# Bias and sample rows of a projection: from thin TensorE products to sums over blocks on the other engines

### What does this kernel compute?

```python
h = rmsnorm(x, g_norm1) * (1 + sc1) + sh1
proj = h @ w_in
```

### What does the change do?

The bias row is now built on all engines but TensorE: VectorE multiplies each block of `kw_raw` by the shift of its partition and adds the eight blocks up in `bias`; ScalarE scales the blocks by the sample's values (in place but for the first), and GpSimd adds them up in `sums_s`. One product per row and window with a matrix of ones then sums over the partitions and puts the row on all of them. The thin products, their evictions and the row selectors are gone; the products with ones stand at other tiles and take turns in two banks. Evictions of tiles 6 to 13, which overwrite `kw_raw`, wait for the sums. Tile 3's load is issued in two parts, the larger one earlier, and two sample columns of the conditioning come before its `x_lo`. Column sums and finishes of tiles are spread anew.

```diff
-COLS_AT = {7: 3, 8: 3, 9: 3, 10: 2, 11: 2, 12: 2, 13: 2}
+COLS_AT = {8: 3, 9: 3, 10: 3, 11: 3, 12: 3, 13: 2}
+FINISH_AT = {8: 2, 9: 2, 10: 2, 11: 2, 12: 3, 13: 2}
...
-TURNS = [("m", 0), ("x", 0)] + [(kind, n) for n in range(1, N_BIAS) for kind in "ms"]
-THIN_AT = {(3, 4): 0, (5, 5): 1, (6, 1): 2, (6, 5): 3}
-TURN_AT = {(3, 6): 0, (4, 1): 1, (5, 7): 2, (6, 1): 3, (6, 3): 4, (6, 5): 5, (6, 7): 6, (7, 1): 7}
+TURNS = [("m", 0), ("x", 0)] + [(kind, n) for kind in "ms" for n in range(1, N_BIAS)]
+THIN_AT = {(3, 4): 0}
+SCALED_AT = {6: (0, 1), 7: (2, 3), 8: (4, 5), 9: (6, 7)}
+TURN_AT = {(3, 6): 0, (4, 1): 1, (7, 1): 2, (7, 3): 3, (8, 0): 4, (11, 1): 5, (11, 3): 6, (12, 3): 7}
...
-OWN_ROW_AT = 12
+OWN_ROW_AT = 13
...
# SyncE: tile 3's load
+            k1 = X_PARTS[-1][0]
+            sp.wait_ge(*split_of("x_lo", 1, k1 - 1))
+            sp.dma_start(xp(3)[0][:, 0:k1, :], xT[3, :, 0:k1, :]).then_inc(x3_in[0], 16)
             sp.wait_ge(*split_of("x_lo", 1))
-            for t in (3, 4):
-                sp.dma_start(xp(t)[0][:, :, :], xT[t]).then_inc(xp_in(t)[0], 16)
+            sp.dma_start(xp(3)[0][:, k1:KT, :], xT[3, :, k1:KT, :]).then_inc(xp_in(3)[0], 16)
+            sp.dma_start(xp(4)[0][:, :, :], xT[4]).then_inc(xp_in(4)[0], 16)
...
# GpSimd
+            def sample_add(k):
+
+                pool.wait_ge(sem("scaled"), k + 1)
+                if k > 1:
+                    pool.wait_ge(sem("sums_s"), k - 1)
+                pool.tensor_tensor(sums_s[:, :], sums_s[:, :], kw_raw[:, k, :], ALU.add).then_inc(sem("sums_s"), 1)
 
             for t in range(NP):
                 for n in ROWS_BESIDE[t]:
                     root(n)
                     if n + 2 < NT:
                         load_rows(n + 2)
+                for k in SCALED_AT.get(t, ()):
+                    if k > 0:
+                        sample_add(k)
...
# ScalarE
+            def sample_scaled(k):
+
+                act.wait_ge(sem("kw_lo"), KT)
+                act.wait_ge(sem("sums"), k + 1)
+                dst = sums_s[:, :] if k == 0 else kw_raw[:, k, :]
+                act.activation(dst, kw_raw[:, k, :], ACT.Copy, scale=hs2[:, k, 0:1]).then_inc(sem("scaled"), 1)
...
                 if t == 6:
 
                     act.wait_ge(sem("kw_lo"), KT)
-                    act.wait_ge(sem("thin_ps"), N_BIAS)
+                    act.wait_ge(sem("sums"), 1)
+                    act.wait_ge(sem("scaled"), 1)
+                if t == 7:
+                    act.wait_ge(sem("sums"), KT)
+                if 7 <= t < NP:
+
+                    act.wait_ge(sem("sums_s"), t - 6)
...
# VectorE
+            for m in range(4, 6):
+                mod_cols(m, (1,))
             x_lo(3)
             sample_sum()
-            for m in range(4, N_SCALE):
+            for m in range(6, N_SCALE):
                 mod_cols(m, (1,))
...
-                ve.tensor_copy(sh_cols[:, :, 0], sh1[:, 0, :])
-                ve.tensor_copy(sh_cols[:, :, 1], hs2[:, :, 0]).then_inc(sem("sh_ready"), 1)
+
+            def prompt_sum(k):
+
+                if k == 0:
+                    ve.wait_ge(sem("kv_ps"), 4)
+                    ve.tensor_scalar(bias[:, :], kw_raw[:, 0, :], sh1[:, 0, 0:1], None, ALU.mult).then_inc(sem("sums"), 1)
+                else:
+                    ve.wait_ge(sem("sums"), k)
+                    stt(out=bias[:, :], in0=kw_raw[:, k, :], scalar=sh1[:, 0, k:k + 1], in1=bias[:, :], op0=ALU.mult,
+                        op1=ALU.add).then_inc(sem("sums"), 1)
...
             shifts()
+            for k in range(4):
+                prompt_sum(k)
             mod_cols(15)
             mod_cols(16)
+            x_lo(7)
+            for k in range(4, KT):
+                prompt_sum(k)
+            mod_cols(17)
+            mod_cols(18)
+            x_lo(8)
             mod_read(1)
...
# TensorE
-                    pe.wait_ge(sem("sh_ready"), 1)
-                    cols, w = win(j)
-                    lhs, rhs = sh_cols, kw_raw[:, :, cols]
...
+                    pe.wait_ge(sem("sums"), KT)
+                    pe.wait_ge(sem("mod_done"), i - 1)
+                    cols, w = win(THIN[n][1])
+                    mm(turn_bank(i)[:, 0:w], ones[:, :], bias[:, cols], start=True, stop=True).then_inc(sem("turn_ps"), 1)
 
             def sample_turn(n):
 
-                pe.wait_ge(sem("mod_done"), TURNS.index(("s", n)))
-                w = win(THIN[n][1])[1]
-                mm(bank[7][:, 0:w], rowsel_s[:, :], thin_sb[:, 0:w], start=True, stop=True).then_inc(sem("turn_ps"), 1)
+                i = TURNS.index(("s", n))
+                pe.wait_ge(sem("sums_s"), KT - 1)
+                pe.wait_ge(sem("mod_done"), i - 1)
+                cols, w = win(THIN[n][1])
+                mm(turn_bank(i)[:, 0:w], ones[:, :], sums_s[:, cols], start=True, stop=True).then_inc(sem("turn_ps"), 1)
```

More of the change, by code:

```diff
@@ L248, in hybrid_step @@
         mask_ts, mask_st = new("mask_ts", [P]), new("mask_st", [P])
-        rowsel = new("rowsel", [P])
         half = new("half", [32])
@@ L253, in hybrid_step @@
         valid, neg = new("valid", [NP]), new("neg", [NP])
-        sh_cols = new("sh_cols", [KT, 32])
         KROW = take(H * P * 4)
@@ L259, in hybrid_step @@
         xs = new("xs", [KT])
-        thin_sb = new("thin_sb", [WIN])
+        thin_sb = new("thin_sb", [CW])
         mod_t = new("mod_t", [2])
@@ L270, in hybrid_step @@
         x3_lo = place("x3_lo", [P, KT, P], F32R, UNUSED)
+        sums_s = place("sums_s", [P, KVG], F32, UNUSED)
         put = within(UNUSED, UNUSED + 4256)
@@ L275, in hybrid_step @@
         H_T = take(2 * OWN * 4)
-        h_t, rowsel_s = place("h_t", [P, 2, OWN], F32, H_T), place("rowsel_s", [P, P], F32, H_T)
+        h_t = place("h_t", [P, 2, OWN], F32, H_T)
         v_picked = place("v_picked", [P, 3 * P], F32, H_T + P * 4)
@@ L318, in wide, with turn_bank @@
             return col.broadcast_to([col.shape[0], n])
+        def turn_bank(i):
+            return bank[6 + i % 2] if i > 1 else bank[7]
         def wins(t):
@@ L356, in x_in @@
             return sem(f"x_in{X_OF[k] % X_SEMS}"), 32 * (X_OF[k] // X_SEMS + 1)
+        x3_in = sem("x_in1"), 32 * (len(X_PARTS) // 2) + 16
         def kw_in(k):
@@ L530, in _ @@
             for t, v in ((half, -0.5), (ones, 1.0), (after, 1.0), (upto, 1.0), (mask_ts, MASKED),
-                         (mask_st, MASKED), (rowsel, 0.0), (rowsel_s, 0.0)):
+                         (mask_st, MASKED)):
                 ins = pool.memset(t[tuple(slice(None) for _ in t.shape)], v)
@@ L537, in _ @@
             select(mask_st, ALU.is_gt, 0.0, 0, 1, -1).then_inc(sem("consts"), 1)
[L539 to L542, removed]
             load_rows(0)
@@ L709, in thin_out @@
             def thin_out(n):
-                act.wait_ge(sem("thin_ps"), n + 1)
+                act.wait_ge(sem("c_ps"), 3)
                 if n > 0:
@@ L718, in x_hi @@
                 raw_x, hi, _ = xp(t)
+                if t == 3:
+                    act.wait_ge(*x3_in)
                 act.wait_ge(*xp_in(t))
@@ L849, in _ @@
                     thin_out(n)
+                for k in SCALED_AT.get(t, ()):
+                    sample_scaled(k)
                 if t == NP:
@@ L1047, in _ @@
             ve.memset(eps[:, :], EPS)
-            ve.memset(sh_cols[:, :, :], 0.0).then_inc(sem("pads_set"), 1)
             def mod_read(n):
@@ L1060, in mod_read @@
                     cols, n_cols = win(j)
-                    ve.tensor_copy(bias[:, cols], bank[7][:, 0:n_cols]).then_inc(sem("mod_done"), 1)
+                    ve.tensor_copy(bias[:, cols], turn_bank(i)[:, 0:n_cols]).then_inc(sem("mod_done"), 1)
                 if n + 1 == N_BIAS:
@@ L1066, in mod_read @@
                     link(tt(bias[:, 2 * HW:KVG], bias[:, 2 * HW:KVG], row_c[:, R_BG:R_BG + NG], ALU.add))
-                    ve.sem_inc(sem("bias_ready"), 1)
-                    ve.wait_ge(sem("bias_ready"), 1)
             def sample_read(w):
@@ L1073, in sample_read @@
                 ve.wait_ge(sem("mod_done"), TURNS.index(("s", 1 + w)))
-                ps, (w0, w1) = bank[7], WINS[w]
+                ps, (w0, w1) = turn_bank(TURNS.index(("s", 1 + w))), WINS[w]
                 for h in range(H):
@@ L1320, in _ @@
             mod_cols(10)
+            mod_cols(11)
             sample_mean()
             x_lo(5)
-            mod_cols(11)
             mod_cols(12)
             mod_cols(13)
+            mod_cols(14)
             x_lo(6)
-            mod_cols(14)
             shifts()
+            for k in range(4):
+                prompt_sum(k)
             mod_cols(15)
             mod_cols(16)
+            x_lo(7)
[4 more added lines that the diff above has]
+            x_lo(8)
             mod_read(1)
[L1332 to L1335, removed]
+            mod_cols(19)
             mod_read(2)
-            mod_cols(19)
-            sample_read(1)
             mod_cols(20)
@@ L1341, in _ @@
             mod_cols(21)
-            sample_read(2)
             done, finished = 22, 0
```

(53 more changed lines are left out.)

### What did one profiled run look like?

One profiled execution on the slowest core, in us unless ns is written; L12 is line 12 of the kernel. 1 busy time (PEld: TensorE's weight loads), 2 busy tenths in 40 slices (PEclk: granted clock), 3 DMA queues, 4 the chain that ended last, 5 costly groups with the idle time before them and its releaser, 6 DMA issues.

```text
span 505.4 us, 9560 instructions; the slowest of 8 cores (502.3 to 505.4 us)
## 1 busy us (share of the span) xinstructions
PE 490.6 (97%) x3709; PEld 479.9 (95%) x3709; DVE 394.4 (78%) x783; ACT 234.4 (46%) x428; POOL 123.4 (24%) x176
## 2 busy tenths in 40 slices
PE   5999999999999999999999999999999999999993
PEld 4888998799999999999999999999999999999993
DVE  2985968889987757956899885977777777789963
ACT  2425243233443145637466664655455456444441
POOL 4000152233442010012555293311221112111110
PEclk9999999999999999999999999999999999999997
DMA  7985999687996112395435766565557975168703
GB/s 200 317 280 132 279 291 292 222 253 242 306 288 197 42 43 84 93 296 175 140 112 158 197 191 206 162 211 173 197 179 196 330 264 186 41 240 277 260 2 83
DMA packets 30509, 99.04 MB, mean 196 GB/s; under 512 B 4224, under 2 KB 6656, under 8 KB 30464
## 3 DMA queue, kind: packets, MB, share of 16 engines
q1 hardware_dynamic: 24832, 80.81, 51.1%
q0 software_dynamic: 3184, 11.28, 6.7%
q10 hardware_dynamic: 2448, 6.35, 4.7%
HBM read 96.84 MB, written 1.58 MB: 195 GB/s over the span
## 4 chain that ended last, share of the span: by engine, by line
PE 89%; DVE 4%; DMA 2%; issue 2%; ACT 2%; DVEq 0%; ACTq 0%
PE banks L1833 17%; PE banks L1834 17%; PE banks L1835 17%; PE banks L1752 10%; PE banks L1753 10%; PE banks L1754 10%; PE banks L1877 2%; DVE col_prod L1103 2%; DMA c_in<-cT 1%; ACT kw_hi L767 1%; DMA xp_both<-xT 1%; PE banks L1703 1%; PE banks L1737 1%; DVE kw_lo L1206 1%; DVE y_sb L1664 0%
## 5 line engine op out<-in xcount | busy, mean ns | idle before, releaser
L1833 PE MATMUL banks<-h_hi,w_lo 128*128 128x260 f32 (+1 forms) x480 | 136.7, 285 | 0.0
L1834 PE MATMUL banks<-h_lo,w_hi 128*128 128x260 f32 (+1 forms) x480 | 135.4, 282 | 0.0
L1835 PE MATMUL banks<-h_hi,w_hi 128*128 128x260 f32 (+1 forms) x480 | 135.3, 282 | 0.0
L868 ACT ACTIVATE w_hi<-raw 128x1024 fp32r<-128x1024 f32 (+1 forms) x92 | 95.5, 1039 | 77.3 <-PE banks L1835 69.7
L1238 DVE TENSOR_TENSOR w_lo<-raw,w_hi 128x1024 fp32r<-128x1024 f32 (+1 forms) x92 | 111.6, 1214 | 23.2 <-ACT w_hi L868 23.0
L1752 PE MATMUL banks<-kw_hi,xp_lo 128*128 128x384 f32 (+2 forms) x288 | 93.8, 326 | 0.0
L1753 PE MATMUL banks<-kw_lo,xp_hi 128*128 128x384 f32 (+2 forms) x288 | 92.1, 320 | 0.0
L1754 PE MATMUL banks<-kw_hi,xp_hi 128*128 128x384 f32 (+2 forms) x288 | 92.1, 320 | 0.0
L1834 PEld LDWEIGHTS banks<-h_lo,w_hi 128*128 128x128 f32 x480 | 90.6, 189 | 0.0
L1835 PEld LDWEIGHTS banks<-h_hi,w_hi 128*128 128x128 f32 x480 | 90.5, 188 | 0.0
L1833 PEld LDWEIGHTS banks<-h_hi,w_lo 128*128 128x128 f32 x480 | 90.3, 188 | 0.0
(11 more groups left out here) (353 smaller groups left out, 860.2 us busy)
## 6 DMA issues: line engine op xcount, KB each, us to landing
raw<-w_up SPq DMA_DIRECT2D x44, 512.0 KB, 4.6
col_w<-ada_cols SPq DMA_DIRECT2D x43, 512.0 KB, 6.8
x_rows<-xr POOLq DMA_DIRECT2D x16, 512.0 KB, 8.1
raw<-w_in SPq DMA_DIRECT2D x16, 512.0 KB, 4.0
raw<-w_down SPq DMA_DIRECT2D x16, 448.0 KB, 5.9
xp_both<-xT ACTq DMA_DIRECT2D x11, 512.0 KB, 4.9
kw_raw<-kvg SPq DMA_DIRECT2D x8, 516.0 KB, 14.5
raw<-w_out SPq DMA_DIRECT2D x8, 512.0 KB, 5.1
```

The source lines that it names most:

```text
L868: act.activation(w_hi[W_SLOT[r]][:, 0:n, :], raw[r % RAW_SLOTS][:, 0:n, :], ACT.Copy).then_inc(sem("hi_done"), 1)
L1833: mm(out, wlo[:, kw, :], xhi[:, kx, :], start=start and n == 0, stop=False)
L1834: mm(out, whi[:, kw, :], xlo[:, kx, :], start=False, stop=False)
L1835: ins = mm(out, whi[:, kw, :], xhi[:, kx, :], start=False, stop=stop and n == len(ks) - 1)
```

### What were the times without the change?

| | before |
|---|---|
| median of 3 runs | 506.52 us (506.17 to 506.59) |
| profiled execution | 507.09 us |
| span of its slowest core | 505.4 us |
| TensorE busy | 490.6 us (97%) |
| VectorE busy | 394.4 us (78%) |
| ScalarE busy | 234.4 us (46%) |
| GpSimd busy | 123.4 us (24%) |
| chain that ended last, TensorE's share | 89% |

### Did it help?

Run time went up by 4.2%.

| | before | changed |
|---|---|---|
| median | 506.44 us (506.17 to 506.59, 4 runs) | 528.04 us (527.69 to 528.20, 4 runs) |
| ratio to before | | 1.0421, 95% interval 1.0403 to 1.0439 |
| profiled execution | 507.09 us | 527.88 us |
| span of its slowest core | 505.4 us | 526.2 us |
| TensorE, VectorE, GpSimd busy | 490.6, 394.4, 123.4 us | 506.9, 418.7, 141.0 us |

The kernel became slower by 21.6 us; 5 us less had been forecast. Executions of the changed kernel come out either near 510 us or, when some cores are granted a lower clock for part of the time, near 528 us or more, and the four of this comparison were of the second kind.

What follows compares the result with a forecast made beforehand. TensorE was taken to bound the kernel, gapless from 49.4 us on; 4.45 us and about 1 us gave 5.4 us, less 0.4 us for friction: 506.5 - 5.0 = 501.5 us, range 500.2 to 504.0.

Steps and rivals of the forecast that it cites:

- The thin products leave TensorE's queue: Tiles 5 to 7: 7.93 us over three plain tiles, less 3.48 us of row products that stay, so 4.45 us go.
- tile 3 starts sooner: At tile 3, where TensorE waited 1.26 us for x_lo: an earlier load lands x_lo about 1 us earlier.
- VectorE's eight sums: Added on VectorE: eight sums of 1032 columns, about 10 us, replacing its waits for thin rows and x_hi.
- A lead of some 4 us: VectorE, after its added sums, was still to be some 4 us ahead before each tile.
- friction: Allowance of 0.4 us taken off the 5.4 us gain.
- over 30 us of room: GpSimd's seven additions and ScalarE's eight scalings were said to have over 30 us until their rows are needed.
- The strongest way to slower: GpSimd's additions slow VectorE; TensorE waits 6.5 us at x_lo of tiles 8 to 14, against 5.4 saved: 507.6 us; slower 0.06.

### Why was the prediction wrong?

The changed kernel became slower because GpSimd's additions hold VectorE's passes, TensorE then stops for want of `x_lo`, and in the executions compared first the granted clock fell besides. With the additions cut to one column the kernel takes 500.95 us. With them it takes 510.03 us in executions without a fallen clock, some 3.5 us over before. The other 18 us of the measured 528.04 are the clock: in each of those four executions at least one pair of cores had a mean of 0.93, and in the one that was traced it stood at 0.81 for some 160 us. That a stop can bring this fall is shown; that it did so in these four is not.

- *The thin products leave TensorE's queue, 4.45 us, and tile 3 starts sooner, 1 us, together 5.4 us.* Right. Without the additions the gain was 5.7 us (506.61 to 500.95), and in the changed kernel tile 3's wait for `x_lo`, 1.26 us before, was gone.
- *VectorE's eight sums add about 10 us.* Right: 0.76 + 3.95 + 5.28 us in the trace. They alone stop nothing; all of them are in the kernel that took 500.95 us.
- *A lead of some 4 us remains before each tile; 0.4 us for friction.* This step failed. No row was given for the lead, yet for VectorE's own work it was about right: with the additions cut to one column, `x_lo` of tile 10 was ready 3.6 us ahead. What was left out is what the additions do to VectorE while they run; they were priced by when their result is needed, with over 30 us of room. Passes of 1.22 us took 3.4, and on one core 13.8 us were lost so, 9.4 of them between `x_lo` of tile 9 and of tile 10. Less the lead of 3.6 that leaves 5.8 us, and TensorE waited 5.73 there; on the four cores whose clock did not fall it stood still for 5.3 to 6.0 us at tiles 9 and 10. It then ran at 1.2 GHz for a few microseconds: on that core tile 10 took 20.09 us where a plain tile takes 11.34. The sum closes: 500.95 + 8.75 = 509.7, measured 510.03. With all the additions in, but twelve of VectorE's passes cut to 16 columns, TensorE had no wait and the kernel took 501.4 us, so it is the lack of lead that turns the held passes into lost time.
- *The strongest way to slower: the additions slow VectorE, and its 10 us more, less 4 us of lead, leave TensorE waiting 6.5 us: 507.6 us.* This named the right engines and the right wait, but slower was given a chance of 0.06, far too small. Its price came from VectorE's own 10 us (less 4 they make 6, not 6.5), and these alone stop nothing; the hold itself had no price. That 6.5 came near the measured 5.7 was luck. The half clock after the stop, 3.0 us, was missing.
- *The clock.* The prediction took the clock as given, since it was 0.99 on every core before. A stop of 5.65 us put into the kernel before, with nothing else of the change, brought a pair of cores or more to a mean of 0.93 or less in nine runs of nine, at 532.78 us; the kernel before, beside it on the same chip, had none in seven. The changed kernel had such cores in eight of fourteen timed runs, but in none of the four on that chip. The two variants without a stop had none in eight, which decides nothing, for they ran beside those four. On another chip the changed kernel had them in four of six runs; with a stop of 1.9 us the kernel before had none in four, and unchanged it had them in one of eleven (564.09 us, four cores at 0.81). So a stop can bring the fall, but it is neither its only cause nor always enough. In the changed kernel's traced execution, one pair fell at 16 us, ahead of anything that the stop could do, and another at about 146 us, 12 and 9 us after TensorE restarted on its two cores. What decides it in one execution stays open.

That VectorE and GpSimd get in each other's way can be read in the Trainium skill, page "SBUF — State Buffer", section "Who interferes with whom": a VectorE instruction with two SBUF inputs contends with a GpSimd instruction that reads SBUF, and the one that issues later is blocked for the whole of the other. The trace agrees on the length: a pass of 0.17 us took 2.93 beside additions of 2.8. On which of the two is blocked it does not decide: one pass of VectorE that took 3.44 us instead of 0.74 is recorded as starting at 114.27 us, ahead of the addition at 114.73, and starts on GpSimd are rough in this record.

### What carries over to other kernels?

An engine that is idle is not free: before work goes to GpSimd, count the passes of VectorE with two inputs in SBUF that will run beside it, and add about the length of one GpSimd instruction for each that meets one (here 2.2 to 2.7 us for each of six). Compare that with the lead that VectorE has before TensorE needs it, over the whole stretch and not per pass, for the delays add up (here 9.4 us against 3.6). Where TensorE runs without a gap on all cores, price a stop at more than its length: 5.7 us of wait cost 8.75 on an undisturbed core, and executions of the same kernel in which pairs of cores were granted 0.81 took 18 us more.

### What did the runs show of the hardware that was not expected?

- A granted clock of 0.81, neither of the two levels, on pairs of cores (0 and 1, 2 and 3, 4 and 5, or 6 and 7) for some 160 us: from 146 to 306 us on core 5 of the changed kernel, from 16 to 178 on core 2, and from 150 to 311 on core 2 of the kernel before with the long stop. In the changed kernel it cost core 5 19 us against core 1, and core 2 13. The other pair of the same die stayed at 1.00, and it ended while TensorE was as busy as before.
- The Trainium skill, page "TensorE: Matmul & The Clock Gate", part 1, has a peak-current limiter at 13/16 of the clock, for a whole die and held while the load lasts. The level of 0.81 agrees; in these traces it took one pair of a die and left the other, and it ended under load, so here the measurement differs. A whole die at a mean of 0.81 to 0.83 came in two of the timed runs (562.49 and 564.09 us).
- A pass of VectorE over 16 columns took nearly as long as one over 1024 (2.93 and 3.4 us) where a GpSimd addition ran beside it.
